# Fp32r latents expansion, page work moved ahead, and weight splits cut in halves in a hybrid decoder kernel

## What was changed

The piece `wkv` is replaced by `wvt` (only the value half, split in hi and lo like other weights); the key half is taken from `wkHi` and `wkLo`, which the pages use already. The latents are copied to `latHi` by ScalarE and subtracted into `latLo` by VectorE, and each 128x512 product is three fp32r matmuls. The first halves `pa0`, `pa1`, `pa2` are issued after `qA`, `sw` and `qa`; the split of `pt0` (pages 0 to 7) is moved earlier for that, `kn3` goes behind `qx`, and the root and scaling of the prompt keys go behind `turned(3)`. The splits of `pt1`, `wo2` and `wo3` are each made in two instructions, at different page steps.

```diff
...
-PIECES += [("wkv", 2048, False)] + [(f"ck{i}", 2 * NW * P, False) for i in range(2)] + [("wkt", 1024, False)]
+PIECES += [("wvt", 1024, True)] + [(f"ck{i}", 2 * NW * P, False) for i in range(2)] + [("wkt", 1024, False)]
...
+AHEAD = 3
+LATER = ("pt1", "wo2", "wo3")
+HI_STEPS = (3, 4, 6, 7, 9, 11)
+LO_STEPS = (4, 5, 7, 8, 10, 11)
...
-UNITS += ["kn0", "kn1", "T1", "ex0", "ex2", "S2", "kn2", "kn3", "qx", "T2", "S3", "qA0", "qA1", "sw0", "sw1"]
-UNITS += ["qa", "rp0", "rp1", "rp2", "rp3", "nw", "T3"]
+UNITS += ["kn0", "kn1", "T1", "ex0", "ex2", "S2", "kn2", "qx", "kn3", "T2", "S3", "qA0", "qA1", "pa0", "sw0", "sw1"]
+UNITS += ["pa1", "qa", "pa2", "rp0", "rp1", "rp2", "rp3", "nw", "T3"]
...
-    UNITS += [f"pa{i}", f"pb{i}"] + PAGE_STEPS.get(i, [])
+    UNITS += ([f"pa{i}"] if i >= AHEAD else []) + [f"pb{i}"] + PAGE_STEPS.get(i, [])
...
-        latT = at("latT", [P, KC, SEQ], o_x + 9216 * 4)
+        latHi, latLo = (at(n, [P, KC, SEQ], o, F32R) for n, o in (("latHi", o_x + 9216 * 4), ("latLo", o_x)))
...
                 act.activation(high(name, 0, n), raw(name, 0, n), ACT.Copy).then_inc(w_hi, 1)
+            def hi_first(name):
+
+                wait_piece(act, name)
+                wait_used(act, hi_after[name])
+                act.activation(high(name, 0, PIECE // 2), raw(name, 0, PIECE // 2), ACT.Copy)
+
+            def hi_second(name):
+                next(weights)
+                act.activation(high(name, PIECE // 2, PIECE // 2), raw(name, PIECE // 2, PIECE // 2), ACT.Copy).then_inc(w_hi, 1)
+
             weights = iter(WEIGHTS[1:])
...
-                act.activation(latT[:, c, :], B(f"lT{c}")[:, :], ACT.Copy).then_inc(free[bank(f"lT{c}")], 1)
+                act.activation(latHi[:, c, :], B(f"lT{c}")[:, :], ACT.Copy).then_inc(lat_hi, 1)
             wait_full(act, "lTn")
...
+            next_hi()
             for i in range(2):
...
             latent_keys((0, 1))
             turned(1)
             exp(2)
-            latent_keys((2, 3))
+            next_hi()
+            latent_keys((2,))
             wait_full(act, "qx")
             act.activation(qX[:, :, :], B("qx")[:, 0:9 * HQ].rearrange("p (c n) -> p c n", c=9), ACT.Copy).then_inc(free[bank("qx")], 1)
+            latent_keys((3,))
             turned(2)
-            exp(3)
-            act.wait_ge(sums, summed("kn"))
-            rms_root("kn", nkn[:, :], nkn[:, :], NOPE)
             for i in range(2):
                 wait_full(act, f"qA{i}")
                 act.activation(qTA[0:QK, i * HP:(i + 1) * HP, :], B(f"qA{i}")[0:QK, 0:HP * RQ].rearrange("p (c n) -> p c n", c=HP)[:, :, 0:OWN],
                                ACT.Copy).then_inc(free[bank(f"qA{i}")], 1)
-            next_hi()
+
+            def first_half(i):
+
+                rows = NEW if i == NPG else slice(0, P)
+                a = "pan" if i == NPG else f"pa{i}"
+                if i >= 3:
+                    act.wait_ge(pg_sum, i - 2)
+                wait_full(act, a)
+                act.activation(sqPage[rows, i % 3, 0:272], B(a)[rows, 0:272], ACT.Square).then_inc(free[bank(a)], 1)
+
+            first_half(0)
+            exp(3)
             for i, n in enumerate((512, NW * P - 512)):
                 wait_full(act, f"sw{i}")
                 act.activation(SW[:, i * 512:i * 512 + n], B(f"sw{i}")[:, 0:n], ACT.Copy).then_inc(free[bank(f"sw{i}")], 1)
+            first_half(1)
             wait_full(act, "qa")
             act.activation(wkHi[:, :, 512:], B("qa")[:, 0:KC * HQ].rearrange("p (c n) -> p c n", c=KC), ACT.Copy).then_inc(qa_hi, 1)
+            first_half(2)
             act.wait_ge(set_, 5)
             for j in range(4):
                 wait_full(act, f"rp{j}")
                 act.activation(ST[:, 0:NPG, :].rearrange("p (g j) n -> p j g n", j=4)[:, j], B(f"rp{j}")[:, 0:P].rearrange("p (g n) -> p g n", n=HQ),
                                ACT.Copy).then_inc(free[bank(f"rp{j}")], 1)
             turned(3)
+            act.wait_ge(sums, summed("kn"))
+            rms_root("kn", nkn[:, :], nkn[:, :], NOPE)
             def page(i):
                 rows = NEW if i == NPG else slice(0, P)
-                a, b = ("pan", "pbn") if i == NPG else (f"pa{i}", f"pb{i}")
-                if i >= 3:
-                    act.wait_ge(pg_sum, i - 2)
-                wait_full(act, a)
-                act.activation(sqPage[rows, i % 3, 0:272], B(a)[rows, 0:272], ACT.Square).then_inc(free[bank(a)], 1)
+                b = "pbn" if i == NPG else f"pb{i}"
+                if i >= AHEAD:
+                    first_half(i)
                 wait_full(act, b)
                 act.activation(sqPage[rows, i % 3, 272:512], B(b)[rows, 0:240], ACT.Square).then_inc(pg_sq, 1)
                 act.activation(SA[rows, i, :], B(b)[rows, 240:272], ACT.Copy).then_inc(free[bank(b)], 1)
...
-                if i in (4, 7, 9):
-                    next_hi()
+                if i in HI_STEPS:
+                    (hi_first, hi_second)[HI_STEPS.index(i) % 2](LATER[HI_STEPS.index(i) // 2])
...
-            wkv = ring[:, slot("wkv"), :].rearrange("p (z c n) -> p z c n", z=2, c=KC)
-
             def decompress(kind, tiles):
-                z = ("kn", "va").index(kind)
                 for t in tiles:
                     b = begin(f"{kind}{t}")
                     for c in range(KC):
-                        ins = mm(b[:, :], latT[:, c, t * P:(t + 1) * P], wkv[:, z, c, :], start=(c == 0), stop=(c == KC - 1))
+                        hi, lo = latHi[:, c, t * P:(t + 1) * P], latLo[:, c, t * P:(t + 1) * P]
+                        if kind == "va":
+                            ins = passes(b[:, :], hi, lo, "wvt", c * W, W, c == 0, c == KC - 1)
+                        else:
+                            mm(b[:, :], hi, wkHi[:, c, 0:W], start=(c == 0), stop=False)
+                            mm(b[:, :], lo, wkHi[:, c, 0:W], start=False, stop=False)
+                            ins = mm(b[:, :], hi, wkLo[:, c, 0:W], start=False, stop=(c == KC - 1))
                     end(f"{kind}{t}", ins)
...
-            wait_piece(pe, "wkv")
+            wait_weights("wvt")
...
             turned(0)
+            pe.wait_ge(wk_lo, 1)
             decompress("kn", (0, 1))
...
             scores(2)
-            decompress("kn", (2, 3))
+            decompress("kn", (2,))
             values(1)
...
             end("qx", turn(b[:, 8 * HQ:9 * HQ], QR4[:, :, :].rearrange("p a r -> p (a r)")))
+            decompress("kn", (3,))
             turned(2)
...
                 end(f"qA{i}", ins)
+
+            def page_half(i, z):
+
+                unit = "ab"[z]
+                unit = f"p{unit}n" if i == NPG else f"p{unit}{i}"
+                rows = slice(0, RQ if i == NPG else P)
+                name = f"pt{i // 8}"
+                dst = begin(unit)[rows, 0:272]
+                w = slice(z * 272, (z + 1) * 272)
+                for c in range(KC):
+                    if i == NPG:
+                        hi, lo = lTnHi[:, c, :], lTnLo[:, c, :]
+                    else:
+                        k = (i % 8) * 256 + c * P
+                        hi, lo = high(name, k, P), low(name, k, P)
+                    mm(dst, hi, wkHi[:, c, w], start=(c == 0), stop=False)
+                    mm(dst, hi, wkLo[:, c, w], start=False, stop=False)
+                    ins = mm(dst, lo, wkHi[:, c, w], start=False, stop=(c == KC - 1))
+                end(unit, ins)
+
+            pe.wait_ge(wk_lo, 1)
+            wait_weights("pt0")
+            page_half(0, 0)
             values(2)
...
                 end(f"sw{i}", ins)
+            page_half(1, 0)
...
             end("qa", ins)
+            page_half(2, 0)
...
             def page(i):
-
-                a, b = ("pan", "pbn") if i == NPG else (f"pa{i}", f"pb{i}")
...
-                    end(unit, ins)
+                if i >= AHEAD:
+                    page_half(i, 0)
+                page_half(i, 1)
...
-            pe.wait_ge(wk_lo, 1)
             wait_evacuated(pe, "qa")
             for i in range(NPG):
-                if i % 8 == 0:
-                    wait_weights(f"pt{i // 8}")
+                if i == 8:
+                    wait_weights("pt1")
                 page(i)
...
+            def lo_half(name, z):
+
+                c0 = z * PIECE // 2
+                if z == 0:
+                    v.wait_ge(w_hi, WEIGHTS.index(name) + 1)
+                ins = v.tensor_tensor(low(name, c0, PIECE // 2), raw(name, c0, PIECE // 2), high(name, c0, PIECE // 2).bitcast(F32), ALU.subtract)
+                if z == 1:
+                    next(weights)
+                    ins.then_inc(w_lo, 1)
...
+            def latents_lo(c):
+                v.wait_ge(lat_hi, c + 1)
+                v.tensor_tensor(latLo[:, c, :], B(f"lT{c}")[:, :], latHi[:, c, :].bitcast(F32), ALU.subtract).then_inc(free[bank(f"lT{c}")], 1)
...
             v.tensor_tensor(cqLo[:, :, :], cqT[:, :, :], cqHi[:, :, :].bitcast(F32), ALU.subtract).then_inc(cq_lo, 1)
+            latents_lo(0)
```

(31 more changed lines are left out.)

## The program it belongs to

```python
def decompress(latent, lw):
    kv = (latent @ lw['w_kvb']).reshape(*latent.shape[:-1], H_A, NOPE_DIM + V_DIM)
    return rmsnorm(kv[..., :NOPE_DIM], lw['g_kn']), kv[..., NOPE_DIM:]
# prompt: latent is (512, 256); sample: 16 pages of (128, 256) plus the new rows
```

## Baseline

| what | value |
| --- | --- |
| median time | 334.27 us |
| profiled execution | 333.77 us, span 332.0 us |
| TensorE matmul busy | 304.3 us (92%) |
| VectorE busy | 219.1 us (66%) |
| ScalarE busy | 210.4 us (63%) |
| TensorE busy, 126 to 142 us | 13.18 of 16 us, clock 0.97 |
| TensorE busy, 142 to 160 us | 18.00 of 18 us, clock 0.84 |
| TensorE busy, 160 to 175 us | 12.02 of 15 us, clock 1.00 |
| TensorE busy, 245 to 305 us | 10.00 of 10 us in each 10 us, clock 1.00 |
| DMA, 245 to 305 us | 327 to 343 GB/s, busy share 0.99 to 1.01 |

### Profiler output for the unedited kernel

The page is one execution under the profiler, slowest core; times in us unless marked ns, Lnnn a source line. Parts: engine busy times, 40 slices in busy tenths (PEclk is TensorE's granted clock), DMA queues, the critical chain, the costliest instruction groups (busy, mean ns, idle before and its releaser), DMA issues.

```text
span 332.0 us, 4484 instructions; the slowest of 8 cores (329.4 to 332.0 us)
## 1 busy us (share of the span) xinstructions
PE 304.3 (92%) x1766; PEld 216.8 (65%) x1766; DVE 219.1 (66%) x252; ACT 210.4 (63%) x304; POOL 43.2 (13%) x54
## 2 busy tenths in 40 slices
PE   0899999999999999789879988899999999999992
PEld 0688899888888344589666846555556668555550
DVE  0660349961568725723676769687998897996774
ACT  2656589432786664736874575869587667984471
POOL 0000140000013345313354301000000000000000
PEclk9999999999999999959999999999999999999998
DMA  6999995899898999999966776799999999999101
GB/s 155 327 319 288 288 318 210 177 147 246 221 320 239 155 172 271 226 251 269 296 220 233 256 244 231 224 351 317 322 354 320 339 341 337 346 335 342 67 0 34
DMA packets 14805, 83.88 MB, mean 253 GB/s; under 512 B 2487, under 2 KB 2500, under 8 KB 7232
## 3 DMA queue, kind: packets, MB, share of 16 engines
q1 hardware_dynamic: 12528, 78.14, 77.2%
q0 software_dynamic: 1968, 5.16, 6.1%
q10 hardware_dynamic: 288, 0.28, 0.7%
HBM read 82.95 MB, written 9.01 MB: 277 GB/s over the span
## 4 chain that ended last, share of the span: by engine, by line
PE 65%; DVE 12%; ACT 7%; DMA 7%; SPq 5%; issue 4%; DVEq 0%; ACTq 0%
PE ps L803 16%; PE ps L805 15%; PE ps L804 15%; DMA ring<-in_wst 7%; PE ps L934 4%; PE ps L793 3%; DVE ringLo L1334 3%; PE ps L1035 2%; PE ps L1037 2%; PE ps L1036 2%; ACT ringHi L486 2%; ACT moreHi L486 1%; SPq L415 1%; SPq L412 1%; PE ps L902 1%
## 5 line engine op out<-in xcount | busy, mean ns | idle before, releaser
L1334 DVE TENSOR_TENSOR ringLo<-ring,ringHi 128x2048 fp32r<-128x2048 f32 (+2 forms) x27 | 58.2, 2158 | 23.5 <-ACT ringHi L486 23.5
L803 PE MATMUL ps<-ringHi,xHi 128*128 128x512 f32 (+2 forms) x144 | 52.8, 367 | 10.8 <-DVE ringLo L1363 9.7
L486 ACT ACTIVATE ringHi<-ring 128x2048 fp32r<-128x2048 f32 (+2 forms) x27 | 48.7, 1808 | 15.3 <-PE ps L805 10.2
L804 PE MATMUL ps<-ringHi,xLo 128*128 128x512 f32 (+2 forms) x144 | 52.4, 364 | 0.0
L805 PE MATMUL ps<-ringLo,xHi 128*128 128x512 f32 (+2 forms) x144 | 52.2, 363 | 0.0
L803 PEld LDWEIGHTS ps<-ringHi,xHi 128*128 128x128 f32 x144 | 27.7, 192 | 15.3 <-DVE ringLo L1363 9.7
L805 PEld LDWEIGHTS ps<-ringLo,xHi 128*128 128x128 f32 x144 | 27.7, 192 | 4.0
L804 PEld LDWEIGHTS ps<-ringHi,xLo 128*128 128x128 f32 x144 | 27.7, 192 | 3.9
L1334 DVE TENSOR_TENSOR ringLo<-ring,moreHi 128x2048 fp32r<-128x2048 f32 x12 | 27.4, 2286 | 3.3 <-ACT moreHi L486 3.3
L805 PE MATMUL ps<-ringLo,fHi 128*68 128x512 f32 (+1 forms) x68 | 25.9, 380 | 0.0
L1334 DVE TENSOR_TENSOR moreLo<-more,ringHi 128x2048 fp32r<-128x2048 f32 x10 | 22.6, 2286 | 4.1 <-ACT ringHi L486 4.1
(11 more groups left out here) (324 smaller groups left out, 612.9 us busy)
## 6 DMA issues: line engine op xcount, KB each, us to landing
ring<-in_wst SPq DMA_DIRECT2D x34, 1024.0 KB, 9.7
more<-in_wst SPq DMA_DIRECT2D x14, 1024.0 KB, 9.0
out_o_ck<-in_ck SPq DMA_DIRECT2D x4, 1022.0 KB, 18.4
out_o_cv<-in_cv SPq DMA_DIRECT2D x4, 1022.0 KB, 20.8
ring<-in_wst SPq DMA_DIRECT2D x5, 768.0 KB, 7.0
xt<-in_xtok SPq DMA_DIRECT2D x4, 512.0 KB, 20.4
xRaw<-in_xT SPq DMA_DIRECT2D x3, 640.0 KB, 13.2
ring<-in_wst SPq DMA_DIRECT2D x2, 896.0 KB, 7.2
```

What stands on the lines that cost most here:

```text
L486: act.activation(high(name, 0, n), raw(name, 0, n), ACT.Copy).then_inc(w_hi, 1)
L803: mm(out, hi, wpart(name, 0, c0, n), start=first, stop=False)
L804: mm(out, lo, wpart(name, 0, c0, n), start=False, stop=False)
L1334: v.tensor_tensor(low(name, 0, n), raw(name, 0, n), high(name, 0, n).bitcast(F32), ALU.subtract).then_inc(w_lo, 1)
```

## A guess before measuring

TensorE was taken to set the pace from about 98 to 195 us; -3.5 + 1.3 - 3.0 + 2.5 - 1.5 = -4.2 us gave 330.1 us, range 327.5 to 333.3 us.

## Timing with the edit

The edit cost 3.9% of the run time.

The changed kernel takes 347.14 us (median of 4 runs, 346.74 to 348.05) where the kernel before takes 334.20 us: a ratio of 1.0394, interval 1.0371 to 1.0417, so 13 us slower. In some executions, of whatever kernel, the cores of one die (0 to 3 or 4 to 7) show a lower granted clock and take longer; a ratio with an interval leaves such executions out, while a median next to it can contain one. The profiled execution of the changed kernel has a span of 346.3 us on its slowest core, 14.3 us more than before.

What follows compares the result with a forecast made beforehand.

Steps and rivals of the forecast that it cites:

- the latents' products: Expansion of the latents: 48 fp32r matmuls 0.23 us apart replace four groups, 14.5 to 11.0 us, 3.5 us saved.
- VectorE's new work: Two subtractions of latents and one of `wvt` ahead of the query work: 1.3 us of new TensorE stall, 101 to 110 us.
- the page halves fill the 2.0 us wait for `SW`: Page halves fill this wait, keep TensorE busy among small matmuls and may spare low clock: 3 us won.
- The way to the other side: `pt0`'s gathers or split late, `pa0` holds the order some 4 us, plus the `KT` stall: 336 us; slower 0.11.
- the stall of 2.5 us: Before the first `KT`: scaling ends about 5 us after `turned(3)`, TensorE has some 2 us of work; about 2.5 us lost.
- the halved splits would take away 1.5 us: Page steps: of waits of 1.7 and 1.3 us behind undivided splits, the halves should take away 1.5 us.
- better clock from page work among small matmuls: Page halves keep TensorE busy among small matmuls, perhaps sparing part of the stretch at clock 0.84; within the 3 us won.

## Afterwards

### Why the prediction was wrong

The main cause of the 13 us: the change makes ScalarE and TensorE need the pages of `pt0` at about 129 to 133 us, and their gathers, which share the DMA engines with the cache copies, land at 134 to 140 us. ScalarE stands 10.8 us, TensorE 9.4 us on the slowest core. The change also made the pages later itself. In the kernel before they landed at 126 to 133 us; now the weights of the values are done with earlier, so the next 1 MB load and a 1 MB cache copy are issued at 119 instead of 130 us, among the gathers. On top comes a wait of 3.9 us at the first `KT`, for the prompt keys' scaling that was put behind `turned(3)`. With all the work that was moved ahead put back, and the passes and halved splits kept, the kernel took 333.47 us, 1.0014 times the time before. With the work left ahead, three of the eight cache copies left out (part of the output is then not written), the gathers issued early and the scaling back in its old place, it took 0.9846 times; the kernel before without the same copies took 1.0003 times.

Point by point:

- That the latents' products go from 14.5 to 11.0 us was right: the new matmuls start 0.23 us apart.
- That VectorE's new work would cost 1.3 us near 101 to 110 us was right in kind and too small. The products of the latents began at 112.03 us instead of 109.33 us, and 0.55 us of these 2.7 us were there before any changed instruction, so 2.1 us. The two waits in it, 0.70 and 1.15 us, end on `latLo`: the banks of `lT0` and `lT1`, which the queries reuse, are now freed by VectorE's subtraction and not by ScalarE's copy.
- The failed step is "the page halves fill the 2.0 us wait for `SW`". I took it that the pages would be there. The way to the other side that I named, `pt0` coming late, is what happened, but at 9.4 us of wait and not 4, and I gave slower only 0.11. I had read when the gathers are issued (by 123 us in the kernel before) and not when they land. Nothing in the kernel before waits for `pt0`, so no wait names it; its split starts at 137.0 us, and on that core the last landing record is at 131.4 us, still 2.5 us behind the 128.9 us at which the changed kernel's ScalarE asks. And I had no term at all for the ring slot: taking `wvt` for `wkv` frees it behind `va3` and not behind `kn3`, and that brings the load of `cv0` and its copy forward by 11 us. With the fp32r passes alone in the kernel before, which do the same, the pages landed at 136 to 139 us on cores 0 to 3 and ScalarE already waited 0.3 to 2.5 us for them, with its split at the old place.
- That the keys' scaling would end about 5 us behind `turned(3)` was right, and the stall of 2.5 us was mis-sized: 3.9 us, and it put TensorE at the low clock again (0.66 from 160 to 175 us, against 1.00 before). How far the low clock reaches differs by core (0.74 on core 1, 0.99 on core 0 in the same stretch). With the scaling alone put back, the ratio on cores 0 to 3 was 1.014 instead of 1.036, some 7 us; two kernels that keep the late scaling took 346.6 and 346.9 us on the same chip, this one 340.1 us.
- That the halved splits would take away 1.5 us was too small: both waits in the page steps, 3.0 us, are gone. But kept without the work ahead, they and the passes brought nothing to the end, since the wait for `SW` behind `pt0`'s split grew from 2.0 to 4.6 us.
- I had counted on better clock from page work among small matmuls. The opposite came, since the work added to hold the clock had to wait; once the pages were there it did hold it (1.00 from 126 to 160 us on core 0 and 0.94 or more on all eight, where the slowest core of the kernel before has 0.97 and 0.84).

The terms close roughly. Moved work, passes and halved splits are worth about -5 us (0.9846); the late scaling about 7 us, from the run without it; what is left of 13 us, about 11 us, falls to the late pages, 9.4 us of wait and the low clock behind it. The last term is a remainder and not measured alone. What part of it the load of `cv0` and its copy cost isn't measured either, as no run puts them back behind `kn3` with the rest kept. The landings give an estimate: in the mean of the cores the pages land 7 us later than in the kernel before (137 against 130 us), and ScalarE waits 10.0 us for them, so some 7 of these 10 us are what the change did to the landing.

What holds the gathers is the traffic. In the kernel before without the three copies near 105 us, the last gather landed 2.6 to 2.8 us after its issue; with these copies 5.9 and 10.6 us; with the load of `cv0` and its copy in their place 7.7 to 10.2 us; and with both, as in the changed kernel, 14.0 to 16.1 us. Issued 4 to 5 us earlier, beside the same copies, the last gather still landed near 140 us, 21 us after its issue. Where the changed kernel had three 1 MB copies of the caches, issued from 106.1 to 108.7 us, put off to 144 us, it landed on the same core 10.5 us after its issue and not 16.0 us; the put-off copies then held the load of `wo2` for 34.5 us, and the kernel took 356 us. The Trainium skill says in "DMA: Bandwidth & Descriptors", section "Issuing engines are not separate DMA queues", that transfers started by the scalar, sync or gpsimd engine all run on the same 16 DMA engines and interleave; by that, the gathers of GpSimd share the engines with the copies and loads of SyncE, and the traces agree, with the 2.6 to 16.1 us above. How the DMA engines share out their time between the queues, no run here isolates.

On the clock: TensorE ran at its high level until it stood for 9.4 us, worked at the low one after it, rose again near 150 us (page matmuls 0.13 us apart), and was at the low one again behind the wait of 3.9 us. The Trainium skill, "TensorE: Matmul & The Clock Gate", section "HAM oscillation — how this bites in real kernels", describes the same pattern, waits for data that make each next piece of work start throttled; this trace agrees, with 0.82, 0.78 and 0.66 in the three stretches from 126 to 175 us.

### What to carry to other kernels

Before work is moved ahead, find the landing time of every transfer that it reads, and not the time of issue: a transfer that nobody waits for may land later than the new place needs it, and the wait shows up in the next kernel under the name of a buffer that stands behind it in the same engine's order. Then ask what the change itself does to that landing: a buffer that is free earlier lets the next load start earlier, and the load can stand in the way of something more urgent. Bulk copies that nobody waits for aren't free either; they set when small gathers and the next weights land, and putting them off only chooses the next victim. And count a new wait of TensorE at more than its length where it comes close behind another one.

### What the runs showed of the hardware

- Issuing a 128 KB page gather earlier into busy DMA engines didn't make it land earlier: on one chip and core, issued at 122.7 us it landed at 137.0 us, and issued at 118.54 us at 139.9 us (DMA share 0.95 from 126 to 142 us).
- The same gather took 2.6 to 2.8 us to land with no 1 MB copy or load issued by SyncE in the 15 us before it, 5.9 and 10.6 us behind three 1 MB copies, and 14.0 to 16.1 us with a 1 MB load and a fourth copy beside it as well.
- A wait of 3.9 us, 14 us after the end of one of 9.4 us, was followed by the low clock: a mean of 0.66 from 160 to 175 us on core 7. Taking this wait out gave back about 7 us.
- One 1 MB load issued just behind four 1 MB copies took 34.5 us to land, where it took 12.5 us in the kernel before, with the last copy issued 11 us ahead of it.
